# One convolution unit instead of four multiplied in fp32, and another bank rule for one-bank units, in a two-block hybrid layer kernel

### What is the reference?

```python
def first_block(x, ...):
    u = rmsnorm(h, g_mix[i])
    proj = u @ w_in[i]
    q, k, v, z, xbc, dt_raw, g_a, g_s = jnp.split(proj, offsets, axis=-1)
    ...                      # rope on q, k
    attn = sliding_window_sink_attention(q, k, v, sinks[i]).astype(x.dtype)
    out_a = attn @ w_attn_br[i]
    xbc = jax.nn.silu(causal_depthwise_conv(xbc, conv_w[i], conv_b[i])).astype(f32)
    ...                      # state space part, gates, w_o, feed-forward
    gate = jax.nn.sigmoid(rmsnorm(h, g_ple[i]) @ w_ple_gate[i])
    h = h + gate * (p[i] @ w_ple_proj[i])
    return rmsnorm(h, g_final)

def second_block(x, ...):
    h = rms_norm(x, mix_norm_g[l])
    proj = h @ w_in[l]       # queries, keys, gates and conv_in: one-bank units in the kernel
    ...
```

### Which lines change?

Of the twelve `xbc` units only number 0 stays `full`; numbers 2, 4 and 6 become `turn`, with their weights split, two banks each and the addition of halves at the end. What the load of running sums waits for (the end of the last `full` unit) moves with it from unit 6 to unit 0. In the assignment of banks a one-bank unit now skips each bank of the unit in front of it, also where that unit has a pair. The seventh unit of the `ple` projection (`ev_pp`, number 6) goes two banks further, and the first unit of the second mixer (`ev_ca`, number 0) takes the second of its three banks; the units behind them follow in the cycle.

```diff
-FULL_XBC = (0, 2, 4, 6)
+FULL_XBC = (0,)
...
         if u.rhs == "MXA" and us[n - 1].rhs != "MXA":
             gb += -gb % len(u.banks)
-        if u.mode in ("one", "parked") and n and not aside and u.banks[gb % len(u.banks)] == us[n - 1].bank:
+        if u.ev == "ev_pp" and u.i == 6:
+            gb += 2
+        front = () if n == 0 else us[n - 1].pair if us[n - 1].bank is None else (us[n - 1].bank,)
+        while u.mode in ("one", "parked") and (
+                u.banks[gb % len(u.banks)] in front or u.ev == "ev_ca" and u.i == 0 and gb % 3 != 1):
             gb += 1
```

### Where does the old version spend its time?

One profiled execution on the slowest core, in us unless ns is written; L12 is line 12 of the kernel. 1 busy time (PEld: TensorE's weight loads), 2 busy tenths in 40 slices (PEclk: granted clock), 3 DMA queues, 4 the chain that ended last, 5 costly groups with the idle time before them and its releaser, 6 DMA issues.

```text
span 2749.5 us, 41637 instructions
## 1 busy us (share of the span) xinstructions
PE 2710.2 (99%) x16606; PEld 2379.9 (87%) x16606; DVE 1962.4 (71%) x2948; ACT 1412.3 (51%) x2094; POOL 101.0 (4%) x189
## 2 busy tenths in 40 slices
PE   8999999999999999999999999999999999999998
PEld 7788888888888888888888889988888888888887
DVE  7568777757677776677666778886787775677764
ACT  6455555544455554455445552247655553455543
POOL 1320000000000000000000000000000000000000
PEclk9999999999999999999999999999999999999999
DMA  7466556555568888888656556863355555555554
GB/s 241 136 199 227 177 179 196 184 184 185 198 220 288 287 281 290 292 284 286 206 176 218 178 177 228 282 228 141 133 190 191 185 197 190 184 193 186 185 194 142
DMA packets 166610, 573.19 MB, mean 208 GB/s; under 512 B 19872, under 2 KB 26736, under 8 KB 165904
## 3 DMA queue, kind: packets, MB, share of 16 engines
q1 hardware_dynamic: 151216, 521.86, 57.0%
q0 software_dynamic: 15056, 48.65, 4.9%
q10 hardware_dynamic: 144, 0.01, 0.0%
HBM read 530.86 MB, written 38.90 MB: 207 GB/s over the span
## 4 chain that ended last, share of the span: by engine, by line
PE 92%; DVE 5%; ACT 1%; DMA 1%; issue 1%; SPq 0%; POOL 0%; DVEq 0%; ACTq 0%; POOLq 0%
PE PS L953 91%; DVE wl L1916 1%; DVE CC L1924 1%; DMA raw<-in_w_in 1%; PE PS L1289 0%; DVE SQA L1916 0%; ACT wh L1374 0%; DMA XC<-KTC 0%; DVE QT L1916 0%; ACT SX1b L1374 0%; DVE H L1916 0%; DMA RO<-QT 0%; DVE Z L1916 0%; PE PS L1157 0%; DVE RB L1975 0%
## 5 line engine op out<-in xcount | busy, mean ns | idle before, releaser
L1916 DVE TENSOR_TENSOR wl<-raw,wh 128x1024 fp32r<-128x1024 f32 (+3 forms) x892 | 1044.4, 1195 | 463.4 <-ACT wh L1374 461.5
L1374 ACT ACTIVATE wh<-raw 128x1024 fp32r<-128x1024 f32 (+3 forms) x892 | 898.2, 1031 | 521.2 <-PE PS L953 416.6
L953 PE MATMUL PS<-CHt,wh 128*128 128x512 f32 x2816 | 885.9, 395 | 0.0
L953 PE MATMUL PS<-BIGt,wh 128*128 128x512 f32 (+1 forms) x2816 | 756.6, 356 | 2.7 <-DVE TA L1916 1.2
L953 PE MATMUL PS<-AHt,wh 128*128 128x512 f32 (+1 forms) x2080 | 637.1, 386 | 14.5 <-DVE wl L1916 11.6
L953 PEld LDWEIGHTS PS<-CHt,wl 128*128 128x128 f32 x2816 | 529.0, 188 | 124.8
L953 PE MATMUL PS<-CHt,wl 128*128 128x256 f32 x2816 | 553.5, 278 | 0.0
L953 PEld LDWEIGHTS PS<-BIGt,wl 128*128 128x128 f32 x2304 | 435.8, 189 | 79.0 <-issue 0.2
L953 PE MATMUL PS<-BIGt,wl 128*128 128x256 f32 x2304 | 498.8, 279 | 0.0
L953 PEld LDWEIGHTS PS<-BIGt,wh 128*128 128x128 f32 x2816 | 435.4, 190 | 7.4 <-issue 4.5
L953 PEld LDWEIGHTS PS<-AHt,wl 128*128 128x128 f32 x1952 | 368.8, 189 | 80.1 <-issue 0.7
(11 more groups left out here) (311 smaller groups left out, 1624.3 us busy)
## 6 DMA issues: line engine op xcount, KB each, us to landing
raw<-in_w_up SPq DMA_DIRECT2D x264, 512.0 KB, 5.1
raw<-in_w_in SPq DMA_DIRECT2D x200, 512.0 KB, 4.2
raw<-in_w_down SPq DMA_DIRECT2D x132, 512.0 KB, 4.3
raw<-in_w_gate SPq DMA_DIRECT2D x88, 512.0 KB, 5.4
raw<-in_w_down SPq DMA_DIRECT2D x56, 384.0 KB, 3.5
raw<-in_w_ssd_br SPq DMA_DIRECT2D x32, 512.0 KB, 4.4
raw<-in_w_o SPq DMA_DIRECT2D x32, 512.0 KB, 4.4
PKR<-in_w_in SPq DMA_DIRECT2D x32, 512.0 KB, 5.7
```

The lines of the kernel that those rows point to most:

```text
L953: return e.matmul(o, l, r, start=start, stop=stop, skip_group_check=True)
L1374: return e.activation(o, x, f, **k)
L1916: return e.tensor_tensor(o, x, y, op)
```

### What were the times without the change?

| | before |
|---|---|
| median of 3 runs | 2749.45 us (2747.68 to 2752.63) |
| the profiled execution, its own time | 2751.34 us |
| its span | 2749.5 us |
| TensorE matmul (PE) busy | 2710.2 us (99%) |
| TensorE weight load (PEld) busy | 2379.9 us (87%) |
| VectorE (DVE) busy | 1962.4 us (71%) |
| ScalarE (ACT) busy | 1412.3 us (51%) |
| GpSimd (POOL) busy | 101.0 us (4%) |
| DMA | 573.19 MB, mean 208 GB/s |

### What did the forecast say?

The prediction took TensorE to set the pace where the change acts: about 9 us spared less 4 us of new waits on low parts gives 5 us less, 2744.0 us, with 2737 to 2755 us as the range.

### Faster or slower?

New time over old: 1.0075, so slower.

| | before | after |
|---|---|---|
| median | 2750.25 us (2746.38 to 2752.63, 6 runs) | 2770.64 us (2769.22 to 2775.14, 6 runs) |
| span of the profiled execution | 2749.5 us | 2769.4 us |
| PE busy | 2710.2 us | 2708.4 us |
| VectorE busy | 1962.4 us | 1977.5 us |
| ScalarE busy | 1412.3 us | 1425.1 us |

The kernel became slower: ratio 1.0075, 95% interval 1.0066 to 1.0085, about 20 us.

A forecast was written before the change was run, and what follows sets the result against it.

The forecast's parts named there:

- TensorE is spared about 9 us: Units 2, 4 and 6 go from 14.1 to 11.2 us each on TensorE, about 9 us less work.
- what TensorE is spared comes off the end: From 120 to 160 us TensorE, busy 38.9 of 40 us, sets the pace, unless another engine takes its place.
- 4 us of new waits on split weights: TensorE waits 4 us more for low parts (`wl`) in the convolution stage, taken from the 9 us spared.
- VectorE as the limit: VectorE limits from 104 to 190 us, TensorE waits 15 us or more for `wl`: 2756 us; slower by over 0.2%: 0.14.
- The additions of halves: Three additions, at the ends of units 2, 4 and 6, estimated at 0.6 us on either ScalarE or VectorE.
- The bank rules: New bank assignment shifts waits by a microsecond either way, as TensorE is hardly ever held by a bank; counted as nothing.

### Why was the prediction wrong?

The prediction was 5 us less than before (2744.0 us, with 2737 to 2755 as the range); measured were 20 us more.

**The main cause.** The kernel lost 20 us (2750.25 to 2770.64 us) because of the order in which splits stand between the steps of the attention's softmax once three units are no longer fp32. The twelve new splits are one part of it. The other is that splits of the units behind, which were done before too, now come two pieces earlier. A split then stands directly behind nearly every softmax step. On VectorE its low part follows the row reductions and waits for the high part, which ScalarE reaches only after the exponentials: 2.78 us of idle VectorE at a time, and behind them the reciprocal that the probabilities, and so TensorE's transposes, need. VectorE's waits for high parts from 120 to 215 us were 17.1 us before the change and 29.2 us after. With ScalarE's order alone changed, the high part ahead of the exponentials, they were 4.5 us, and the kernel took 2747.37 us with all the work of the change in it, against 2750.86 us for the kernel before on that chip (ratio 0.9983 to 1.0002, level with it). That run also moves the high parts that stood behind softmax steps before the change; what this does to the kernel before was not measured. The Trainium skill, "TensorE: Matmul & The Clock Gate", section "Architectural detail: the array is 16× 32×32, not 1× 128×128", says that the queues of ScalarE and VectorE are strict FIFO; the trace agrees, as VectorE stood idle for 2.78 us at a low part while convolution work that waited for nothing of it stood behind.

**TensorE is spared about 9 us: right as work, wrong as time.** The prediction took 14.1 us for an fp32 unit and 11.2 us for a split one. The split units do run at 0.70 us for two high and two low products. But the statement that what TensorE is spared comes off the end took a busy share near 100% for a limit. With the fp32 units shortened to the same length and nothing added, the kernel fell only from 2749.71 to 2746.65 us (ratio 0.9980 to 0.9999, so 0.3 to 5.5 us); in its trace the stage ended 6.9 us earlier, with waits of 2.0 us for the softmax (0.3 before) and 1.1 us for the attention's output (0.2 before). The long fp32 stretches had covered a part of the attention's chain.

**4 us of new waits on split weights: the step that failed.** The prediction compared sums of VectorE's busy time, looked for the waits at the low parts that TensorE multiplies, and counted only the added splits, not that others move forward. TensorE's wait for low parts even fell, from 1.9 to 1.3 us. Its waits for the softmax rose from 0.3 to 17.5 us (13.4 us for one buffer, 4.1 us for the other), and one of 3.1 us came for VectorE to take the attention's output out of its bank. All its idle time from 80 to 340 us rose from 3.1 us (256.90 of 260 us busy) to 22.7 us (237.33 of 260).

**The clock, left out of the sum.** The gaps also cost clock. After the 6.65 us gap at 139 us, TensorE starts four products every 1.28 us until 144.4 us and every 0.70 us from 145.2 us:

```profile
143.13 1.05 PE L957 MATMUL PS<-AHt,wh 128*128 128x512 f32 x2
144.41 0.75 PE L957 MATMUL PS<-AHt,wh 128*128 128x512 f32 x2
145.23 0.62 PE L957 MATMUL PS<-AHt,wh 128*128 128x512 f32 x2
145.93 0.63 PE L957 MATMUL PS<-AHt,wh 128*128 128x512 f32 x2
```

The granted clock of the windows from 120 to 180 us is 0.86, 0.88 and 0.91 of 2.4 GHz, where it was 1.00 before, so part of them ran at the lower level of 1.2 GHz. The sum of the stage, 9 us spared against 19.6 us more idle time, gives a loss of 10.6 us, where 17.8 us are seen. Three such slow stretches follow the gaps of 6.65, 3.36 and 3.43 us at 139, 171 and 202 us. Measured by the starts of the same work at full pace, they cost an estimated 2.5, 1.6 and 1.5 us, 5.6 of the other 7.2 us; the rest is open. A slow stretch counts as busy, which is one reason why TensorE's busy time fell by 1.8 us (2710.2 to 2708.4 us) and not by 9.

**VectorE as the limit, named as the strongest way to the other side (2756 us).** It pointed at the right engines, with the wrong mechanism: it had TensorE wait 15 us or more for low parts, and it waited 1.3 us. VectorE was busy for only 13.4 us of 20 on average from 120 to 220 us. The kernel of the change loses 20.4 us against the one before. With the low parts of the twelve new splits cut to 8 of 1024 columns (14 us of work) it loses 7.8 us less, with the high parts cut (12 us of work) 0.3 us less, and with both 12.8 us less. That looks like VectorE being nearly full, but the run with the other order shows VectorE doing the same work with 16.2 to 17.0 us of 20 busy and the loss gone. Even with both parts cut short, VectorE still waited 28.5 us for high parts, 21.3 us of it ahead of whole low parts of other units: the work that is queued matters, and the order in which the rest of it stands.

**The additions of halves, estimated at 0.6 us on either engine.** The size was near: the trace has 0.65 us on ScalarE and 0.75 us on VectorE for one. They are harmless: cut short beside the short splits, they changed 2756.70 to 2757.16 us, which is within what the runs scatter.

**The bank rules, counted as nothing.** Alone they measured 2.2 us (2751.30 for 2749.09 us), with an interval that holds no change. Without them, though, the fp32 part takes 2777.96 us: three more two-bank units shift the cycle of banks, and the first one-bank unit of the second mixer waits 10.6 us for a bank of the unit in front of it. So the rule repairs a damage that the other half of the change does 1,400 us later.

### What carries over to other kernels?

Where two in-order engines hand work back and forth, look at what stands directly behind each producer in each queue, and not only at the sums of busy time: a two-step operation, high part on one engine and low part on the other, did best here ahead of the long step of the first engine, in the time in which that engine waits anyway (2747.37 us for 2770.64 us). When a unit stops holding its input buffers for long, ask which later work its release lets forward, and where that work then lands. A TensorE that is busy all the time does not show that it alone sets the pace; follow the chain of waits of the work beside it, and ask how much of it the long matmuls cover. Where buffers are handed out in a cycle, a unit that takes one more shifts every later assignment, so look for collisions far behind the change.

### What did the runs show of the hardware?

Work beside TensorE hid behind fp32 matmuls here: 32 of their records in 7.17 us needed nothing of ScalarE or VectorE, while the same two pieces of weights as split products ask ScalarE for 1.03 us and VectorE for 1.20 us each, and take TensorE 5.6 us. And ScalarE and VectorE, busy for 54 and 66% of the time from 100 to 220 us (64.5 and 79.3 us of 120), were together the limit, by waiting for each other in turn: before the change they had been busy for as long (62.3 and 80.4 us) while TensorE lost 2.4 us of these 120 us and not 22.0 us. After the gaps of 6.65, 3.36 and 3.43 us TensorE ran for some microseconds at about half its pace (four products every 1.28 us for 0.70 us).
